# Token rows, router products and weight transfers of 2 MB in a two-layer mixture-of-experts backbone

### What is the reference?

```python
def rms_norm(x, gain, eps=NORM_EPS):
    y = xf * lax.rsqrt(jnp.mean(xf * xf, axis=-1, keepdims=True) + eps)
    ...
def fourier_mixer(h, w_out):
    hg = h.astype(jnp.float32).reshape(bsz, t, FOURIER_GROUPS, FOURIER_GROUP_DIM)
    f = jnp.fft.fftn(hg, axes=(1, 3), norm='ortho').real
    return f.reshape(bsz, t, D_MODEL).astype(h.dtype) @ w_out
...
def moe_ffn(h, router_w, router_b, w_gate, w_up, w_down):
    gates = route_grouped_top2(h, router_w, router_b).astype(h.dtype)
    out = jnp.zeros_like(h)
    for e in range(N_EXPERTS):
        u = jax.nn.silu(h @ w_gate[e]) * (h @ w_up[e])
        out = out + gates[:, e:e + 1] * (u @ w_down[e])
    return out
```

### Which lines change?

The ring has 14 slots; a transfer fills two neighbouring ones, for expert weights and for both projections. During each projection, TensorE turns every finished tile of x (not normalised) into token rows and forms its router product with router weights that hold the gain; ScalarE squares it. The normalisation is a factor per token in the expert stage, gain and shift are applied when gathered rows leave PSUM. Gathers take two experts instead of four. In the Fourier stage x is turned first, the factor per token is put into the DFT matrix, the gain into the copy out, and the shift into column 0. The last record's stores go through the sync queue instead of GpSimd's. Cut to its core:

```diff
-SLOTS = 12
+SLOTS = 14
...
+    def record_out(eng, hp, rec_sem, tri_sem):
...
+            record_out(sp, HP - 1, b.rec_last, b.tri_last)
...
-            record_out(HP - 1)
...
-        wait(sp, self.used, n - (SLOTS - 1))
-        sp.dma_start(self.tile[:, n % SLOTS, :], src).then_inc(self.full[n % SLOTS], 16)
+        wait(sp, self.used, n + 1 - (SLOTS - 1))
+        sp.dma_start(self.tile[:, n % SLOTS:n % SLOTS + 2, :], src.rearrange("q p n -> p q n")
+                     ).then_inc(self.full[n % SLOTS // 2], 16)
...
+def project(pe, b, p_o, o_evac, first=0, after=lambda j: None):
...
+        after(j)
...
-    for n in range(first, first + count):
+    for n in range(first, first + count, 2):
-        b.ring.load(sp, b.d["experts"][l, e, q], ahead=ahead + n)
+        b.ring.load(sp, b.d["experts"][l, e, q:q + 2], ahead=ahead + n)
...
+                own.inc(dve.tensor_tensor(b.rg[:, l], b.router[:], by_expert(mcol[:, l, 4 * KT:5 * KT]), ALU.mult))
+                link(dve.tensor_tensor(rs[:], b.router[:], by_expert(mcol[:, l, 3 * KT:4 * KT]), ALU.mult))
+                link(dve.tensor_reduce(rsum[:, l * E:(l + 1) * E], rs[:].rearrange("p k e -> p e k"), AX.X, ALU.add))
...
+class Turned:
+    def __init__(self, b, name, l, p_flip, p_log, p_sum, made, st):
+        self.b, self.l, self.p_flip, self.p_log, self.p_sum, self.made = b, l, p_flip, p_log, p_sum, made
+        self.squared, self.added, self.flipped, self.flip_out = S("squared"), S("added"), S("flipped"), S("flip_out")
+        self.logits, self.summed = S("logits"), S("summed")
+        self.sq = b.sb(f"{name}_sq", [P, 2, T], st)
+        self.acc = b.sb(f"{name}_acc", [P, T], st)
+        for t in range(KT):
+            act.wait_ge(self.made, t + 1)
+            wait(act, self.added, t - 2)
+            act.activation(self.sq[:, t % 2, :] if t else self.acc[:], self.b.x[:, t, :], ACT.Square
+                           ).then_inc(self.squared, 1)
+            if t:
+                self.act_flip(act, t - 1)
+        self.act_flip(act, KT - 1)
+        act.activation(self.b.rstd[:], self.p_sum, ACT.Sqrt, scale=1.0 / D, bias=self.b.eps[:, 0:1])
+    def act_flip(self, act, t):
+        act.wait_ge(self.flipped, t + 1)
+        act.activation(self.b.htok[:, :, t * P:(t + 1) * P],
+                       self.p_flip[:, t % 2, 0:T].rearrange("p (a c) -> p a c", a=2), ACT.Copy
+                       ).then_inc(self.flip_out, 1)
+    def dve(self, dve, t):
+        if 0 < t < KT - 1:
+            dve.wait_ge(self.squared, t + 1)
+            wait(dve, self.added, t - 1)
+            dve.tensor_tensor(self.acc[:], self.acc[:], self.sq[:, t % 2, :], ALU.add).then_inc(self.added, 1)
+    def pe(self, pe, t):
+        b = self.b
+        pe.wait_ge(self.made, t + 1)
+        wait(pe, self.flip_out, t - 1)
+        for tt in range(2):
+            mm = pe.transpose(self.p_flip[:, t % 2, tt * P:(tt + 1) * P], b.x[:, t, tt * P:(tt + 1) * P], b.ident[:])
+        mm.then_inc(self.flipped, 1)
+        for tt in range(2):
+            mm = pe.matmul(self.p_log[:, tt, 0:E], b.x[:, t, tt * P:(tt + 1) * P], b.rg[:, self.l, t, :],
+                           start=t == 0, stop=t == KT - 1)
+        if t == KT - 1:
+            mm.then_inc(self.logits, 1)
+    def pe_sums(self, pe):
+        pe.wait_ge(self.added, KT - 2)
+        pe.wait_ge(self.squared, KT)
+        for tt in range(2):
+            for last, part in enumerate((self.acc[:], self.sq[:, (KT - 1) % 2, :])):
+                mm = pe.matmul(self.p_sum[:, tt:tt + 1], part[:, tt * P:(tt + 1) * P], self.b.ones[:, 0:1],
+                               start=not last, stop=bool(last))
+    def dve_logits(self, dve):
+        dve.wait_ge(self.logits, 1)
+        dve.tensor_copy(self.b.logit[:], self.p_log[:, :, 0:E])
...
+            def after(j):
+                if j == 2:
+                    pe.wait_ge(rg_ready, 1)
+                    pe.matmul(p_m[:, 2 * 96:2 * 96 + LAYERS * E], b.ones[:], rsum[:], start=True, stop=True
+                              ).then_inc(sb_ready, 1)
+                    turned.pe(pe, 0)
+                turned.pe(pe, j - 1)
+
+            project(pe, b, p_o, o_evac, first=2, after=after)
+            turned.pe(pe, KT - 1)
+            pe.wait_ge(sb_out, 1)
+            turned.pe_sums(pe)
...
-            norm.pe_sum(pe)
-
-            for k in range(KT):
-                norm.ready(pe, k)
-                mm = pe.matmul(p_x[0:E, 1, 0:T], b.router[:, k, :], hT[:, k, :], start=k == 0, stop=k == KT - 1)
-            mm.then_inc(logits, 1)
-            pe.wait_ge(scored, 1)
-            for tt in range(2):
-                mm = pe.matmul(p_t[:, 1, tt * E:(tt + 1) * E], sT[:, tt * P:(tt + 1) * P], b.ident[0:E, 0:E],
-                               start=True, stop=True)
-            mm.then_inc(score_turned, 1)
-            norm.pe_flip(pe)
...
+            def gather(pair):
+
+                if pair:
+                    pe.wait_ge(hot_ready, 1)
+                wait(pe, g_act, 3 * pair)
+                wait(pe, g_dve, 2 * pair)
+                for r in range(ROUNDS):
+                    if r in (2, 4):
+                        pe.wait_ge(g_act, 3 * pair + r // 2)
+                    if r == 3:
+                        pe.wait_ge(g_dve, 2 * pair + 1)
+                    if r < 4:
+                        pe.wait_ge(token_scaled, 2 * (r // 2) + 2)
+                        for j in range(4):
+                            k = 4 * r + j
+                                mm = pe.matmul(p_x[:, r % 2, j * 2 * CAP:(j + 1) * 2 * CAP],
+                                               htok[:, tt, k * P:(k + 1) * P], hot[:, tt, 2 * pair:2 * pair + 2, :],
+                        pe.wait_ge(hotq_ready, pair + 1)
+                        for tt in range(2):
+                            mm = pe.matmul(p_x[:, 0, tt * P:(tt + 1) * P], hotq[:, tt], b.ident[:],
+                                           start=True, stop=True)
...
+            act.activation(junk[:, 0:1], b.eps[:, 0:1], ACT.Sigmoid)
+            act.wait_ge(z_ready, 1)
+            act.activation(s[:], z[:], ACT.Sigmoid).then_inc(scored, 1)
+            for half in range(2):
+                for tt in range(2):
+                    cols = htok[:, tt, half * (D // 2):(half + 1) * (D // 2)]
+                    act.activation(cols, cols, ACT.Copy, scale=b.rstd[:, tt:tt + 1]).then_inc(token_scaled, 1)
+
...
+            link(dve.reciprocal(b.rstd[:], b.rstd[:]))
+            for tt in range(2):
+                own.inc(dve.scalar_tensor_tensor(z[:, tt, :], b.logit[:, tt, :], b.rstd[:, tt:tt + 1],
+                                                 b.sbias[:, l, :], ALU.mult, ALU.add))
+            own.wait()
+            dve.sem_inc(z_ready, 1)
...
+            one_hot(0, 2).then_inc(hot_first, 1)
+            one_hot(2, E).then_inc(hot_ready, 1)
...
+            def evacuate_gathered(pair):
+                for r in (1, 3):
+                    dve.wait_ge(g_ready, ROUNDS * pair + r + 1)
+                    for j in range(4):
+                        k = 4 * r + j
+                        ins = dve.tensor_scalar(hg[:, pair % 2, k, :], p_x[:, 1, j * 2 * CAP:(j + 1) * 2 * CAP],
+                                                gain[:, k:k + 1], shift[:, k:k + 1], ALU.mult, ALU.add)
+                    ins.then_inc(g_dve, 1)
...
-            norm.pe_sum(pe)
-            norm.pe_flip(pe)
-            norm.flips_out(pe)
-            pe.wait_ge(dft_in, 32)
+            for r in range(8):
+                wait(pe, flip_out, r - 1)
+                for j in range(4):
+                    mm = pe.transpose(p_f[:, r % 2, j * P:(j + 1) * P],
+                                      x[:, 4 * (r % 4) + j, (r // 4) * P:(r // 4 + 1) * P], b.ident[:])
+                mm.then_inc(flipped, 1)
+            pe.wait_ge(dft_ready, 1)
...
+            for i in range(4):
+                act.wait_ge(flip_out, 2 * i + 2)
+                act.activation(junk[:, i * (D // 2):(i + 1) * (D // 2)],
+                               htok[:, i // 2, (i % 2) * (D // 2):(i % 2 + 1) * (D // 2)], ACT.Square,
+                               accum_out=ssq[:, i:i + 1]).then_inc(squared, 1)
+            act.wait_ge(summed, 1)
+            act.activation(b.rstd[:], b.rstd[:], ACT.Sqrt, scale=1.0 / D, bias=b.eps[:, 0:1]).then_inc(rooted, 1)
...
+                own.inc(dve.tensor_scalar(dft_t[:, tt, :], dft_t[:, tt, :], b.rstd[:, tt:tt + 1], None, ALU.mult))
...
+            dve.scalar_tensor_tensor(ab[:, :, 0], shift, float(T // 16), ab[:, :, 0], ALU.mult, ALU.add
+                                     ).then_inc(dc_ready, 1)
```

More of the change, by code:

```diff
@@ L289, in chunks @@
         return ap.rearrange("p (c t) -> p c t", t=C)
+    def record_out(eng, hp, rec_sem, tri_sem):
+        for dr in range(2):
+            if dr:
+                eng.wait_ge(t_evac, hp * 3 + 1)
+                eng.dma_start(d["rec"][bass.ds(hp, 1)][0, :, 0:DIR_LEN], rec[:, 0:DIR_LEN]
+                               ).then_inc(rec_sem, 16)
```

(135 more changed lines are left out.)

222 lines of the change are left out of this document (82 added, 140 removed).

### Where does the old version spend its time?

How to read it: one execution, slowest core, us unless ns; L and a number is a source line. 1 busy time by engine, 2 the same in 40 slices (tenths; PEclk the granted TensorE clock), 3 DMA queues, 4 the chain that set the end, 5 groups by cost and what they waited for, 6 DMA issues and landing times. The chain is left out here.

```text
span 2549.1 us, 30560 instructions
## 1 busy us (share of the span) xinstructions
PE 2231.4 (88%) x12134; PEld 1182.9 (46%) x12134; DVE 838.0 (33%) x1698; ACT 438.1 (17%) x797; POOL 233.1 (9%) x445
## 2 busy tenths in 40 slices
PE   5599999889869887676979999998789899999986
PEld 1144444334434545565854444433478654444333
DVE  2013444678747963234020111111230201111112
ACT  2122222222211133330021011100120210111000
POOL 1101333322220001220000000000000000000000
PEclk9699999999879998778989999999999899999999
DMA  9778999988467963618417999999814269999995
GB/s 348 300 278 344 365 357 368 371 342 322 148 233 293 405 251 134 250 19 323 149 66 290 421 421 420 421 422 421 360 34 150 82 251 422 420 421 421 421 421 222
DMA packets 129704, 771.73 MB, mean 303 GB/s; under 512 B 33072, under 2 KB 39200, under 8 KB 43056
## 3 DMA queue, kind: packets, MB, share of 16 engines
q1 hardware_dynamic: 101584, 721.23, 69.9%
q0 software_dynamic: 9328, 39.09, 4.3%
q10 hardware_dynamic: 18672, 9.72, 1.5%
HBM read 727.18 MB, written 42.80 MB: 302 GB/s over the span
## 5 line engine op out<-in xcount | busy, mean ns | idle before, releaser
L1900 PE MATMUL p_gu<-ring,hg 128*64 128x512 f32 x2048 | 452.7, 597 | 27.3 <-DMA ring<-in_experts 25.9
L487 PE MATMUL p_in<-arena 128*128 128x512 f32 (+1 forms) x896 | 352.5, 541 | 9.4 <-DVE rkv L783 6.6
L1900 PEld LDWEIGHTS p_gu<-ring,hg 128*64 128x64 f32 x2048 | 147.6, 138 | 309.9 <-issue 307.6
L487 PEld LDWEIGHTS p_in<-arena 128*128 128x128 f32 x896 | 167.0, 193 | 203.3 <-issue 190.2
L1921 PE MATMUL p_d<-ring,uT 128*64 128x512 f32 x1024 | 228.2, 595 | 4.4 <-DMA ring<-in_experts 2.1
L454 PE MATMUL p_mod<-arena,scol 128*32 128x512 f32 x1216 | 172.1, 651 | 52.5 <-DMA arena<-in_mod_w 28.4
L2089 DVE TENSOR_TENSOR act_g<-act_g,p_gu 64x512 f32<-64x512 f32 x32 | 22.1, 692 | 529.5 <-ACT act_g L1992 529.5
L1921 PEld LDWEIGHTS p_d<-ring,uT 128*64 128x64 f32 x1024 | 71.4, 137 | 144.5 <-issue 130.8
L1936 PE MATMUL p_x<-comb,mixT 128*128 128x256 f32 x512 | 127.6, 392 | 12.1 <-DVE x L2076 5.8
L2084 DVE COPY mixT<-p_d 64x1024 f32<-64x1024 f32 x32 | 39.3, 1227 | 268.1 <-PE p_d L1921 268.1
L1878 PE MATMUL p_x<-mixT,htok 128*128 128x256 f32 x512 | 117.5, 390 | 5.8 <-DVE mixT L2066 5.8
(11 more groups left out here) (325 smaller groups left out, 2170.3 us busy)
## 6 DMA issues: line engine op xcount, KB each, us to landing
ring<-in_experts SPq DMA_DIRECT2D x384, 1024.0 KB, 19.6
arena<-in_mod_w SPq DMA_DIRECT2D x192, 1024.0 KB, 8.0
arena<-in_w_in SPq DMA_DIRECT2D x38, 1024.0 KB, 7.5
scratch_rec<-rec POOLq DMA_DIRECT2D x8, 2180.0 KB, 13.7
ring<-in_w_out SPq DMA_DIRECT2D x16, 1024.0 KB, 19.9
ring<-in_f_out SPq DMA_DIRECT2D x16, 1024.0 KB, 19.6
arena<-scratch_rec SPq DMA_DIRECT2D x4, 3592.0 KB, 13.4
rec_rc<-scratch_rec SPq DMA_DIRECT2D x4, 3592.0 KB, 17.2
```

The lines of the kernel that those rows point to most:

```text
L487: mm = pe.matmul(p_in[:, bank, 0:cols.stop - cols.start], wring[:, slot, k * P:(k + 1) * P], hT[:, k, cols], start=k == 0, stop=k == KT - 1)
L1900: mm = pe.matmul(p_gu[side * C:side * C + C, j % 2, :], hg[:, (j // 4) % 2, k, (j % 4) * CAP:(j % 4 + 1) * CAP], w[side][:, kk * NB:(kk + ...
```

### How long did it take before?

| | |
|---|---|
| median of three runs | 2549.72 us (2545.10 to 2550.05) |
| profiled execution, its own time | 2550.74 us |
| its span in the profile | 2549.1 us |
| TensorE matmul busy | 2231.4 us (88%) |
| TensorE weight load busy | 1182.9 us (46%) |
| VectorE busy | 838.0 us (33%) |
| ScalarE busy | 438.1 us (17%) |
| GpSimd busy | 233.1 us (9%) |
| moved by DMA | 771.73 MB, mean 303 GB/s |

### Did it help?

The kernel now needs 2.7% less time.

The changed kernel took 2477.01 us (median of four runs, 2475.85 to 2479.70) beside 2547.41 us for the kernel before on the same chip: ratio 0.9726, interval 0.9709 to 0.9744, 70 us less.

What follows compares the result with a forecast made beforehand. The weight stream at 413 GB/s sets the end of each expert layer; between the layers TensorE's own chain sets the time. Terms -27 -21 -12 +22 +5 -8 -4 = -45 us give 2505 us, range 2482 to 2532.

Steps and rivals of the forecast that it cites:

- The openings: Before each expert layer's first gate product: serial work leaves, about 27 us saved in the first layer, 21 in the second.
- The gathers inside the layers: Expert layers: gathers stay even, with twice the passes at 0.12 us each instead of 0.25 us.
- The rival: Narrow passes wait for weight loads at 0.19 us: gathers cost 31 us more, others 13; 2580 us; slower given 0.05.
- The last record on the sync queue: Stores of the last record: moving them to the sync queue gives about -4 us.
- The projections: Added transposes and narrow passes cost 22 us for 32 tiles; two more slots ahead of x cost 5 us.
- The Fourier opening: Before the Fourier projection: the sum and normalisation in front of the flips go, about 12 us saved of 54.
- The ring: Expert layers: two more slots preloaded save 5 us a layer, coarser release takes back one; -8 us in all.

### Why the prediction had the direction right and the size wrong

The forecast was 2505 us, 45 us less, with 2482 as the lower bound; it came to 2477 us, 70 us less. The main cause of the measured gain is that serial work left the openings of the two expert layers, in which the ring is full and nothing else can go on: together they went from 110.4 to 43.6 us. Forming token rows, squares and router products during the projections brought, alone, 42 us of the 70 (2506.14 beside 2548.19 us): in its trace 46 us less in the openings and 15 less in front of the Fourier projection, for 18 more in the projections. Of the rest, some 21 us lie in the same openings once gathers take two experts instead of four, and 8 us are the last record's stores.

- **The openings: this step failed.** An opening runs from the last projection product to the first gate product of an expert layer. The forecast put the two at 27 and 21 us saved; the traces show 33.9 and 32.9, which is 19 of the 26 us between the forecast and the two traces. The mechanism was right and the size wrong, in two places. The lengths before the change were too short, by 10 us together. The second opening was taken from a window cut by eye, 47 us long; first and last starts of the products give 55.0 us. The first was read as 51.8 us from the first square, while the 26 us to be left were counted from the last projection product, 3.6 us earlier; like for like it is 55.4 less 26, or 29.4 us saved, and not 27. And the length after the change was too long, by 8 us together: 26 us against 21.5 and 22.1. The 26 us were put down as one lump for the ranking, a gather of two experts and barriers, without a price for each, so which part was too large cannot be told from it. The trace has 5.2 us to the scores, 6.2 us of ranking, and 10.15 us from the one-hot comparison to the first gate product.
- **What the narrow gather is worth in front of a layer.** The forecast argued that gathers of two experts instead of four stay even over the kernel. That holds inside the expert layer, where the weights' stream sets the end. In front of the first gate product the stream waits for TensorE, and every microsecond less of gather is one less of waiting. With gathers of four experts and the comparison made whole before them, the openings took 31.6 and 32.5 us; with gathers of two and the first part of the comparison apart, at the same ring, 21.8 and 21.5, so 20.8 us in two layers. No run has the narrow gathers alone, but in the first layer the timelines put 1.9 us of the 10 to the comparison and the rest to the gather and what follows it. In the opening a pass of the narrow gather took 9.21/64 = 0.144 us and not the forecast 0.12. In the 6.60 us between the scores and the gather TensorE was busy for 1.46 us, and the granted clock was 0.51 there and 0.80 on average during the gather, so part of the gather ran at the lower of the two levels (1.2 GHz, not 2.4).
- **The gathers inside the layers** went as said. By the groups by form for the first layer, before and after, with count, busy us and mean ns:

```profile
L1878 PE MATMUL p_x<-mixT,htok 128*128 128x256 f32 x192 | 43.0, 382 | 0.0
```

```profile
L1896 PE MATMUL p_x<-mixT,htok 128*128 128x128 f32 x448 | 52.4, 278 | 0.0
```

  52.4/448 is 0.117 us a pass, against the forecast 0.12. (The row it was read from, eight passes in 1.05 us, gives 0.13.) The rival, in which each pass has to wait for its load of weights at the 0.19 us that a load takes beside wide passes, fell here. So gathers do stay nearly even over a layer with its opening, 256 x 0.224 = 57 us before and 512 x 0.117 = 60 us after, by the prices inside the layer; but half of the first gather has moved out of the opening into the layer. The Trainium skill, in "TensorE: Matmul & The Clock Gate", section "LDWEIGHTS (loading the stationary operand)", gives a load of 128 columns an estimated 107 ns; the trace lists more for such a load, 190 ns, while the passes come every 117 ns. The 9 us more that the gathers take in a layer were paid out of TensorE's waits for weights: at the same ring of 12 slots of 1 MB, these waits fell from 26.4 to 11.8 us in the two layers when the gathers became narrow, and the layers kept their length within 1 us.
- **The last record on the sync queue** was put at 4 us, without a reason for the size; this term was too small as well. The first product of the output projection came 10.4 us earlier (1154.5 instead of 1164.9 us). With the stores back on GpSimd's queue the kernel took 8 us more by the medians, and the next stage started 11.5 us later. Before the change every engine started that stage 11 us after the last store was issued; with the sync queue only ScalarE, which waits for the record by a semaphore, is held, until 9.1 us after that issue. That the end of a stage waits for stores on GpSimd's queue to land is what the times suggest; no run took it apart further.
- **The projections** were put at +22 us for the added passes and +5 because the load of x, the token stream, stands behind two more slots of the ring. They grew by 14.5 and 9.3 us, together 23.8, of which 3.8 are x (144.0 us with 14 slots, 140.2 with 12). The passes are 20 and x is 4, so both are right within 2 us.
- **The Fourier opening** was put at -12 us and gave -9.5. The mechanism gives more: 15.6 us with 12 slots (58.7 instead of 74.3). The two extra slots took 6 of them back, a cost that the forecast did not see: the two DFT tables follow the ring's transfers on the same queue and landed 12.2 and 15.5 us after their issue instead of 7.7 and 10.4, and the scaling of the DFT matrix waited 5.1 us for the later one instead of 0.2. That 9.5 is near 12 is therefore in part luck.
- **The ring** was put at -8 us in the expert layers, and they are 5.4 and 3.0 us shorter. Its whole is nothing: with 12 slots and 1 MB transfers the changed kernel took 2476.68 us, with 12 slots and 2 MB 2478.10, with 14 and 2 MB 2477.01. The 5.4 and 3.0 are spent on x (3.8, foreseen as 5) and on the DFT tables (6, not foreseen). With x and the tables taken out from behind the extra slots the kernel took 2465.94 us, ratio 0.9685 (0.9659 to 0.9711) beside the changed kernel's 0.9726 (0.9709 to 0.9744), two intervals that touch; its stages show 3.5 and 4.6 us back. The size of a transfer did nothing that can be measured: 421 GB/s with 1 MB as with 2 MB. The Trainium skill, in "DMA: Bandwidth & Descriptors", section "Bandwidth", lists 341 GB/s for 1 MB and 425 for 16 MB, issued from GpSimd, by which larger ones should pay; here, issued from the sync queue, 1 MB ran at 421 already. An estimate: before the change some eight of them were under way at a time (19.6 us from issue to landing, at 2.5 us of stream each).

What the sum shows: the two terms that were right in kind and too small, openings and store queue, miss by 25 us together (19 and 6); projections, Fourier opening and ring miss by 3 us or less each.

### What carries over to other kernels?

A stage that waits for a stream and the opening in front of it are two different accounts: in the stage extra work can be free, in the opening, where the prefetch buffer is full, each microsecond counts at full price, so what stands ahead of the first product should be priced item by item, also when its total over the kernel stays even. Take borders of stages from first and last starts of a product, not from windows cut by eye. A deeper prefetch ring pushes every small load that shares its queue further back; here that cost as much as the depth gained.

### What did the runs show of the hardware?

- A border behind stores on GpSimd's queue took 11.1 us from the end of the last store's issue to the next stage's first product (754.20 to 765.30 us), with the same stores on the sync queue 1.1 us (752.68 to 753.82 us).
- With many transfers under way the rate was 421 GB/s for pieces of 1 MB and of 2 MB, and for 12 and 14 slots.
- At a granted clock of 1.00 (2.4 GHz), passes of 128 columns with a fresh 128 x 128 weight load each ran at 0.117 us, of 256 columns at 0.224 us (43.0/192): the load did not hold the narrow ones to 0.19 us, although that is the median duration listed for it beside both.
- Two tables issued on another queue than the ring of 14 slots landed after 8.3 and 12.3 us instead of 12.2 and 15.5; behind 12 slots on the ring's queue they landed after 7.7 and 10.4. The Trainium skill, in "DMA: Bandwidth & Descriptors", section "Queues, rings and completion order", has each DMA engine take descriptors in ring order within a queue and change in turn between queues. The earlier landings agree with that in direction; how the engines shared their time between the queues no run here shows.
